# A ring of gathered tiles: slots shared out by expected release in place of strict turns

## The edit

Slots are no longer `place % RING`. A function that runs while the program is built walks through the same sequence of gathers and gives each the slot whose expected release comes first: a U tile is counted as held for 8 places, a V tile for 14. Each gather waits for the tile that held its slot before it, and each reader waits for the slot's count of uses. The sequence of the gathers is as before.

```diff
-STRIDE = 2 * SLOTS
+HELD_U, HELD_V = 8, 14
 LEAD, TAIL = 60, 4
 RUN = 4
...
-        def landed(eng, c, place):
-            r = slot(c, place)
-            eng.wait_ge(got[r], 16 * ((c * STRIDE + place) // RING + 1))
+        def gather_order():
+            for j in range(SLOTS):
+                yield "u", 0, j
+            for j in range(LEAD):
+                yield "v", 0, j
+            for c in range(NX - 1):
+                for b in range(0, SLOTS - TAIL - LEAD, RUN):
+                    for j in range(2 * b, 2 * b + 2 * RUN):
+                        yield "u", c + 1, j
+                    for j in range(LEAD + b, LEAD + b + RUN):
+                        yield "v", c, j
+                for j in range(SLOTS - TAIL, SLOTS):
+                    yield "v", c, j
+                for j in range(LEAD):
+                    yield "v", c + 1, j
+            for j in range(LEAD, SLOTS):
+                yield "v", NX - 1, j
+
+        def share_slots():
+            free_at, uses, holder, at_ = [0] * RING, [0] * RING, [None] * RING, {}
+            for place, (table, c, j) in enumerate(gather_order()):
+                r = min(range(RING), key=lambda i: (free_at[i], i))
+                uses[r] += 1
+                at_[table, c, j] = r, uses[r], holder[r]
+                holder[r] = "%s_used" % table, c * SLOTS + j + 1
+                free_at[r] = place + (HELD_U if table == "u" else HELD_V)
+            return at_
+
+        shares = share_slots()
+
+        def landed(eng, table, c, j):
+            r, uses, _ = shares[table, c, j]
+            eng.wait_ge(got[r], 16 * uses)
             return r
-        def slot(c, place):
-            return (c * STRIDE + place) % RING
...
-                freed(c, u_place(c, j))
-                gather("u", idx_u, j, slot(c, u_place(c, j)))
+                gather("u", idx_u, j, freed("u", c, j))
...
+            def freed(table, c, j):
+                r, _, holder = shares[table, c, j]
+                if holder is not None:
+                    pool.wait_ge(S[holder[0]], holder[1])
+                return r
```

More of the change, by code:

```diff
@@ L63 @@
 ATT_T = 3 * NQ
-STRIDE = 2 * SLOTS
+HELD_U, HELD_V = 8, 14
 LEAD, TAIL = 60, 4
 RUN = 4
-MIXED = 3 * (SLOTS - TAIL - LEAD)
 G2_AT, TURN = 30, 56
@@ L270, in similar @@
             return bank(2 * u + i // 4)[:, (i % 4) * NK:(i % 4 + 1) * NK]
[L272 to L284, removed]
-        def landed(eng, c, place):
-            r = slot(c, place)
-            eng.wait_ge(got[r], 16 * ((c * STRIDE + place) // RING + 1))
-            return r
-        def slot(c, place):
-            return (c * STRIDE + place) % RING
+        def gather_order():
[28 more added lines that the diff above has]
+            eng.wait_ge(got[r], 16 * uses)
+            return r
         q_scr = nc.dram_tensor("q_scr", (NX, P, 4 * P), F32, kind="Internal").ap()
@@ L545, in v_gather @@
                     pool.sem_inc(S["v_opened"], 1)
[L546 to L567, removed]
-                else:
-                    j = 2 * RUN * (n // (3 * RUN)) + n % (3 * RUN)
-                    pool.wait_ge(S["u_used"], c * SLOTS + (SLOTS + j + 1))
@@ L572, in mixed_gathers @@
[L572 to L579, removed]
-                    v_gather(c, j)
-            def lead_gathers(c):
-                for j in range(LEAD):
-                    v_gather(c, j)
@@ L587, in _ @@
[L587 to L594, removed]
+                gather("v", idx_v[c % 2], token(j), freed("v", c, j))
+            def freed(table, c, j):
[3 more added lines that the diff above has]
+                return r
@@ L597, in _ @@
+            for table, c, j in gather_order():
+                if table == "u":
+                    u_gather(c, j)
+                else:
+                    v_gather(c, j)
         @block.scalar
@@ L1329, in u_slots @@
                 for j in range(lo, hi):
-                    r = landed(dve, c, u_place(c, j))
+                    r = landed(dve, "u", c, j)
                     V.tensor_tensor_reduce(ring[:, r, :], ring[:, r, :], hx_cur, 1.0, 0.0, ALU.mult, ALU.add,
@@ L1767, in v_slots @@
                     pe.wait_ge(S["sel_ready"], c * SLOTS + j + 1)
-                    r = landed(pe, c, v_place(c, j))
+                    r = landed(pe, "v", c, j)
                     for b in range(2):
```

## What the kernel has to compute

```python
def one(xc):                                  # a chunk of 128 tokens
    ...                                       # 8 heads x 16 best product keys: idx (128, 8, 16)
    g = softmax(top_s, axis=-1)
    act = gelu(einsum('nhkd,nd->nhk', u[idx], xc))
    return einsum('nhk,nhkd->nd', g * act, v[idx])
```

## Baseline

| what | value |
|---|---|
| median of 3 runs (lowest, highest) | 3560.65 us (3552.96, 3580.93) |
| profiled execution, and its span | 3545.29 us, 3543.5 us |
| busy: TensorE, VectorE, GpSimd, ScalarE | 73%, 60%, 61%, 22% |
| gathers' DMA queue | 1090.65 MB, 81.5% of 16 engines' span |
| one gather on GpSimd (L530): U, V | 946 ns, 953 ns |
| one U product (L1331), one V matmul (L1770) | 1218 ns, 656 ns |
| granted TensorE clock | 0.841 of full speed |

### One profiled run, no edit

One profiled execution on the slowest core, in us unless ns is written; L12 is line 12 of the kernel. 1 busy time (PEld: TensorE's weight loads), 2 busy tenths in 40 slices (PEclk: granted clock), 3 DMA queues, 4 the chain that ended last, 5 costly groups with the idle time before them and its releaser, 6 DMA issues.

```text
span 3543.5 us, 28657 instructions
## 1 busy us (share of the span) xinstructions
PE 2582.7 (73%) x8934; PEld 1156.2 (33%) x8934; DVE 2121.6 (60%) x4655; ACT 771.5 (22%) x1823; POOL 2170.9 (61%) x2227
## 2 busy tenths in 40 slices
PE   7997846686678767786578677875788677744598
PEld 4774424223323232324232332233233323111122
DVE  4458579756666566566565666766566665655400
ACT  2227502022212221222112211222122212100112
POOL 6990026556666666666566666666566665666665
PEclk9999867797788878887789788987888788966799
DMA  8323239789899999999899999999899999999998
GB/s 278 109 80 122 78 131 341 307 305 369 327 370 362 383 349 356 351 379 363 318 353 360 371 371 373 355 383 376 319 366 370 369 356 341 380 369 368 374 372 324
DMA packets 327583, 1144.92 MB, mean 323 GB/s; under 512 B 46213, under 2 KB 49797, under 8 KB 325256
## 3 DMA queue, kind: packets, MB, share of 16 engines
q0 software_dynamic: 299520, 1090.65, 81.5%
q1 hardware_dynamic: 27914, 52.44, 4.2%
HBM read 1134.57 MB, written 8.39 MB: 323 GB/s over the span
## 4 chain that ended last, share of the span: by engine, by line
PE 39%; issue 15%; POOL 12%; DVE 11%; another core or an unknown queue 10%; DMA 8%; ACT 4%; SPq 1%; DVEq 0%; POOLq 0%; ACTq 0%
PE psum L1770 18%; POOL arena L530 12%; DMA arena<-in_v,arena 6%; DVE arena L1331 4%; PE psum L1703 4%; PE psum L1638 3%; PE psum L1519 3%; PE psum L1657 2%; DMA arena<-in_u,idx_u 2%; PE psum L1606 2%; PE psum L1497 1%; PE psum L1626 1%; ACT arena L744 1%; PE psum L1645 1%
## 5 line engine op out<-in xcount | busy, mean ns | idle before, releaser
L1331 DVE CUSTOM_DVE_ANT_0 arena<-arena,psum 128x1024 f32<-128x1024 f32 x1024 | 1221.7, 1218 | 470.9 <-DMA arena<-in_u,idx_u 405.4
L1770 PE MATMUL psum<-arena 128*32 128x512 f32 x4096 | 1244.2, 656 | 232.6 <-DMA arena<-in_v,arena 196.7
L530 POOL DMA_INDIRECT arena<-in_u,idx_u x1024 | 968.2, 946 | 618.6 <-issue 284.5
L530 POOL DMA_INDIRECT arena<-in_v,arena x1024 | 976.0, 953 | 546.5 <-issue 258.9
L1770 PEld LDWEIGHTS psum<-arena 128*32 128x32 f32 x4096 | 330.7, 116 | 1076.2 <-issue 986.6
L821 ACT ACTIVATE arena<-arena 128x32 f32<-128x32 f32 x1024 | 286.3, 315 | 1417.4 <-PE psum L1770 734.8
L1626 PE MATMUL psum<-ident,arena 128*128 128x128 f32 x560 | 119.0, 341 | 312.8 <-issue 209.7
L1703 PE MATMUL psum<-wbig,arena 128*128 128x512 f32 x512 | 248.2, 638 | 18.9 <-issue 17.7
L1638 PE MATMUL psum<-arena,v 128*64 128x128 f32 x1120 | 222.8, 386 | 29.9 <-ACT arena L744 19.0
L1638 PEld LDWEIGHTS psum<-arena,v 128*64 128x64 f32 x1120 | 206.0, 207 | 50.2 <-ACT arena L744 33.8
L1606 PE MATMUL psum<-kT,arena 64*128 64x512 f32 (+1 forms) x384 | 174.8, 593 | 37.1 <-ACT arena L733 21.3
(11 more groups left out here) (241 smaller groups left out, 2129.4 us busy)
## 6 DMA issues: line engine op xcount, KB each, us to landing
arena<-in_w_mod POOLq DMA_DIRECT2D x32, 512.0 KB, 4.2
arena<-in_u,idx_u POOLq DMA_INDIRECT x1024
arena<-in_v,arena POOLq DMA_INDIRECT x1024
wbig<-in_wq SPq DMA_DIRECT2D x1, 7168.0 KB, 21.3
arena<-in_xin SPq DMA_DIRECT2D x5, 1024.0 KB, 6.4
arena<-in_w_mod SPq DMA_DIRECT2D x2, 2048.0 KB, 10.6
wbig<-in_w_mod SPq DMA_DIRECT2D x2, 2048.0 KB, 20.4
arena<-in_xin SPq DMA_DIRECT2D x8, 512.0 KB
```

Source lines behind the costliest of these rows:

```text
L530: pool.indirect_dma_start(ring[:, r, :], None, t[table], bass.IndirectOffsetOnAxis(idx[:, j:j + 1], 0)).then_inc(got[r], 16)
L1331: V.tensor_tensor_reduce(ring[:, r, :], ring[:, r, :], hx_cur, 1.0, 0.0, ALU.mult, ALU.add, act_[:, j:j + 1]).then_inc(S["u_used"], 1)
L1770: ins = M(bank(4 + b)[QP * q:QP * q + QP, :], lhsT=sel[:, j % SELS, :], rhs=ring[:, r, 512 * b:512 * b + 512], start=(i == 0), stop=(i == ...
```

## Expected

The prediction took the gathers' transfers to bound the kernel from about 540 us on. From 3560.7 us it took off 50 for waits for TensorE and added 10 for new waits on VectorE: 3521 us, range 3460 to 3580 us.

## Timing with the edit

Run time went up by 2.8%.

The changed kernel takes 3660.67 us (median of 10 runs, 3647.59 to 3673.34); the kernel before, run beside it, takes 3557.02 us (median of 10). The ratio is 1.028, with an interval of 1.025 to 1.031: slower, by some 100 us. The profiled execution took 3660.32 us, at a granted clock of 0.832 (before 0.841).

What follows compares the result with a forecast made beforehand.

Steps and rivals of the forecast that it cites:

- the transfers bound the stream: From about 540 us on, transfers of 2048 gathers of 512 KB bound the kernel, at 305 to 383 GB/s.
- runs of V gathers alone keep their turns: In the eight V-only stretches of 60 gathers, turns stay strict and 134 us of waits for TensorE stay.
- some 111 us of waits for TensorE: GpSimd's waits for TensorE in mixed stretches and at the ends: 245.6 - 134 = about 111 us.
- most of the waits for TensorE should go: In mixed stretches V slots are reused after some 15 places, not 11, so most of about 111 us of waits go.
- the 50 us: Time saved from the waits for TensorE in mixed stretches and at the ends, counted as under half of about 111 us.
- 10 us for new waits on VectorE: Just behind each V run U slots come round early, adding 10 us in all of GpSimd waiting for VectorE.
- a full DMA queue: GpSimd's 222.8 us of waits on "remote", read as a full queue that hides short slot waits; so under half counted.
- The prediction's case for a slower kernel: U slots reused after 5 to 9 places: attention adds 10 us per mixed stretch, 3630 us; slower by over 1%: 0.16.

## Review

### Why the prediction was wrong

The prediction was 3521 us, faster; the change takes 3660.67 us, 2.8% more than before (1.025 to 1.031).

**The main cause** is the unequal release. GpSimd starts all gathers in one order, so one gather that waits for its slot holds back every gather behind it. The change gives the slots of about half of the U tiles in the mixed stretches back after 8 places or fewer (9.0 on average over all, where it was 11). VectorE, which has to be done with that tile, leaves the U products from time to time for the next chunk's attention and waits there for TensorE. GpSimd now runs into these pauses: its waits for VectorE went from 92.9 to 307.0 us. What the V tiles were given in exchange saved it next to nothing: its waits for TensorE were 245.6 us before and 245.7 us after. V tiles, whose slots may now lie for 11 to 17 places, were used later, on average 13.4 us after the start of the gather in place of 10.7 in the first six mixed stretches, in which U and V are gathered alternately beside the next chunk's attention (recorded ends of each tile's last matmul). Those six stretches became 108 us longer, nearly all of the 115 us between the two spans: GpSimd waited 214 us more for VectorE in them, 9 us less for TensorE, and 97 us less between gathers that wait for no slot ("remote" in the profile).

It is the two halves together. With the change's slots and its early waits for U, but with GpSimd waiting for V tiles as strict turns would, the kernel took 3606.11 us, 1.2% over before instead of 2.8%, and the six stretches were 27 us longer instead of 108; GpSimd then waited 219.1 us for VectorE. Strict turns with the early waits for U added took 3593.30 us, 1.1% over, with 18 us in the six stretches; half of the gathers have two waits there, which may be part of that loss. Nor was 8 to 14 merely too strong a split, or split the wrong way: 9 to 13 cost 1.3%, and 12 to 9, the opposite one, 1.2%, with 150 us more of waits for TensorE. Thirteen slots split unevenly cost 1.5%; the same thirteen in strict turns cost 0.4%, or nothing where each gather still waited for the one eleven places earlier. Nor is the granted clock the cause, 0.832 as against 0.841 before: those thirteen slots in strict turns ran at 0.832 too.

**Step by step.**

- That the transfers bound the stream and the change adds no work was right: the bytes stayed as they were, and no engine's busy time moved by more than about 2%. But a stream of transfers is only as full as its feeder keeps it. In the fifth mixed stretch the DMA share fell from 0.94 to 0.89 while GpSimd stood.
- That runs of V gathers alone keep their turns was right: their eight stretches took 713.0 us before and 715.9 us after. The estimate of some 111 us of waits for TensorE outside them was near too; in the mixed stretches they were 104 us.
- **The step that failed: "most of the waits for TensorE should go."** In the seven mixed stretches they went from 104 to 111 us, in the first six of them from 102 to 93 us, so the 50 us that the prediction took off for them were not there. The prediction took a wait to be a matter of distance, so many places more, so much less wait. The trace of before could have said otherwise. In its first six mixed stretches U tiles were held for 6.5 places on average and V tiles for 8.0, and 94% of the U tiles and 84% of the V tiles for no more than nine. Strict turns of eleven already left both their margin. Of the 102 us, 80 came from ten waits of over 4 us, the longest 13.4 us, and three places more do not bridge those: gathers start at least 1.24 us apart, so three are worth about 4 us, an estimate. After the change seven such waits still made 74 of the 93 us.
- **The step mis-sized:** 10 us for new waits on VectorE, just behind each V run. The whole growth of these waits was 214 us, and nearly all of it lay within the mixed stretches, where they went from 22 to 236 us, 36 us more in each of the first six. They were not just behind the V runs either: of the 235 us in the first six, 24 fell on the first 24 gathers of a stretch.
- That a full DMA queue, as the prediction read the waits on "remote", hides about half of a slot wait was an argument about a gain that did not come. The waits on "remote" fell from 222.8 to 107.1 us, 116 us as against 214 us of new waits for VectorE. That fits the reading that GpSimd was less often far ahead, but no run shows that a full queue is what "remote" stands for.
- The prediction's case for a slower kernel named the mechanism, few places between a U gather and the reuse of its slot while attention keeps VectorE, at 10 us in each of seven mixed stretches. It was 18 us in each of the first six, 108 us in all, and nothing in the seventh (275.5 and 275.9 us), which has neither attention nor routing of a later chunk beside it. That difference is the clearest sign that the short distance costs only with that work beside the stream. The later release of V, which makes the larger part of the loss, was not in that case.

**What stays open.** That the later release of V, on top of the early U slots, costs the larger part is shown by the run without it; why it does is seen only as an association. The time of a block of 12 gathers (eight U, four V) in the first six mixed stretches, 17.3 us before as the median, spreads more after the change. Of 96 blocks 14 took less than 15.7 us before and 24 after; 11 took 20 us or more before and 37 after. With V waited for as in strict turns, and the early U waits kept, 20 took 20 us or more. At one point of the changed kernel (1242 to 1250 us) transfers ran at 420 GB/s while VectorE stood waiting for attention scores, and from 1252 to 1256 us at 27 GB/s. VectorE's idle time ahead of the score maxima does not explain the loss: it was 79 us in all before and 124 us in the change, but 149 us in the kernel with strict turns and early U waits, which lost far less. Whether a burst of transfers delays the attention beside it, or the attention's pauses make the bursts, no run settled. The run that held the change's slots to strict turns, at 3640.80 us, can't be read for it, since each gather has two waits there and it lost time even where slots and turns were those of before (757.2 us in the V-only stretches as against 713.0). Two of the kernels with a part of the change, the ones at 1.1% and 1.2%, lost about 17 us in these stretches too, for which I have no reason; so the part that the early U slots cost by themselves, 1.2% by the kernel with one wait for each gather, may hold something else.

### What to carry to other kernels

Before giving two kinds of tiles unequal turns in a ring, measure from the trace how long each is held, from gather to last use, beside the work that shares the engines. Here the two were nearly alike, 6.5 and 8.0 places; equal turns were the best of the splits tried, and an early turn for one made the in-order feeder wait for it. A wait that comes from pauses of 7 to 13 us is not cured by three more places, or by two more slots. And when a wait is moved from one engine to another, look up what that second engine does in the same stretch: a pause that nobody waited for becomes a wait of the whole stream.

### What the runs showed of the hardware

A second semaphore wait ahead of each gather seems to be dear on GpSimd. In the kernel that held the change's slots to strict turns, a gather held up for over 1 us by its second wait mostly started some 0.75 us after the release, as against 0.26 us behind a U product with one wait, and the eight V-only stretches took 757.2 us with two waits and 711.5 to 735.8 us in the kernels with one, with slots in the same turns.

The records of TensorE's matmuls can end long before their result is seen. In the changed kernel the six score matmuls are recorded until 1242.6 us, and the score maximum on VectorE, which waits for them, starts at 1250.8 us. The Trainium skill ("Perfetto Trace Analysis", section "Tensor Engine Instruction (MATMUL, LD_WEIGHTS)") says that the profiler estimates a matmul's end from its size and does not observe it; the 8.2 us here fit that. What held the result back in those 8.2 us the trace does not show.

Neither the gather nor the product became slower: a gather still landed about 6 us after its start (its last recorded landing, median), the U product still took 1218 ns, and the starts of two gathers were at least 1.235 us and most often 1.243 us apart in both kernels.
